# Sums of squares taken from TensorE to VectorE, and reciprocal roots moved earlier in ScalarE's queue

### What does this kernel compute?

```python
D_MODEL = 1024; SEQ = 2048; EPS = 1e-6; D_FF = 2816

def rms_norm(x, g=None):
    y = x * lax.rsqrt(jnp.mean(x * x, axis=-1, keepdims=True) + EPS)
    return y if g is None else y * g

def conv_ffn(xn, w_up, conv_w, conv_b, w_down):
    S = xn.shape[1]
    h = xn @ w_up                                     # (S, 2 * D_FF)
    hp = jnp.pad(h, ((0, 0), (CONV_WIDTH - 1, 0), (0, 0)))
    hc = conv_b
    for j in range(CONV_WIDTH):
        hc = hc + hp[:, j:j + S] * conv_w[j]
    g, u = jnp.split(hc, 2, axis=-1)
    return (jax.nn.silu(g) * u) @ w_down

def reference(x, ...):
    for layer in range(2):
        if layer == 0:
            h = retention(rms_norm(x, a_norm_pre), a_w_in, a_w_out)
            x = x + rms_norm(h, a_norm_post)
        else:
            # keys and values from rms_norm(x, kv_norm) @ w_kv
            h = diff_attention(rms_norm(x, b_norm_pre), ...)
            x = x + rms_norm(h, b_norm_post)
        h = conv_ffn(rms_norm(x, ffn_norm_pre[layer]), ...)
        x = x + rms_norm(h, ffn_norm_post[layer])
    return x
```

### Which lines change?

It has two parts. In the retention the reciprocal root of ranges 2 and 3 is issued by ScalarE ahead of the sum of squares (`sqj`) of chunks 4 and 5 and not at their end, and range 3 has a buffer of its own, so that it no longer waits for the normalization of range 2. In the feed-forward networks VectorE adds up the squares of the eight down-projection chunks of a range in `rstd_p` (f32; the last sum is written as bf16 over the last square), and one matmul sums the result over the partitions. The matmul for the last group of a half is issued after the first eight matmuls of what follows. The roots for the norm of the next ranges are issued by ScalarE after the second square of the second range instead of the fourth, and after group 8 instead of 9. A square's buffer is released by the engine that read it.

```diff
@@ -162,6 +162,11 @@
     wv_f = buf("wv_f", BIG + 32 * KB, [8, 512], F32)
     wg_f = buf("wg_f", X1, [8, 512], F32)
     rstd_a = misc("rstd_a", [512], F32)
+    rstd_a3 = buf("rstd_a3", O + 118 * KB, [512], F32)
+
+    def root_at(r):
+        return rstd_a3 if r == 3 else rstd_a
+
     xs = xr
     yT = [buf(f"yT{r}", BIG + r * 16 * KB, [16, 512], BF16) for r in range(NR)]
 
@@ -519,12 +524,12 @@
 
         def root(r):
             act.wait_ge(a_stat.sem, a_stat[r, 7])
-            if r > 0:
+            if 0 < r < 3:
                 act.wait_ge(a_xn.sem, a_xn[r - 1, 7])
             act.preload_act_table_set("natural_log_exp_and_others")
-            act.activation(out=rstd_a, in_=PS(2 if r else 7), func=AF.Ln, bias=epsb, scale=1.0).then_inc(*a_ln.inc(r))
+            act.activation(out=root_at(r), in_=PS(2 if r else 7), func=AF.Ln, bias=epsb, scale=1.0).then_inc(*a_ln.inc(r))
             act.wait_ge(a_ln.sem, a_ln[r])
-            act.activation(out=rstd_a, in_=rstd_a, func=AF.Exp, scale=-0.5).then_inc(*a_rs.inc(r))
+            act.activation(out=root_at(r), in_=root_at(r), func=AF.Exp, scale=-0.5).then_inc(*a_rs.inc(r))
             if r > 0:
                 act.preload_act_table_set("silu_and_others")
 
@@ -594,6 +599,8 @@
                 silu(i + 1)
             if r is not None:
                 square(r, 6)
+            if i in (4, 5):
+                root(STAT_AT[i])
             act.wait_ge(a_o.sem, a_o[i])
             if i > 0:
                 act.wait_ge(a_ms.sem, a_ms[i - 1])
@@ -606,8 +613,6 @@
             for w, j in first + second:
                 if j == 3:
                     cast_q(w)
-            if i in (4, 5):
-                root(STAT_AT[i])
         act.wait_ge(a_tr.sem, a_tr["last"])
         yT_out(63)
 
@@ -620,7 +625,7 @@
                     dve.wait_ge(a_cast_a.sem, a_cast_a["g", 1])
             for c in range(c0, c1):
                 dve.scalar_tensor_tensor(out=xn_r[r][:, c, :], in0=xs[r][:, c, :], scalar=gain(0, c),
-                                         in1=rstd_a, op0=ALU.mult, op1=ALU.mult).then_inc(*a_xn.inc((r, c)))
+                                         in1=root_at(r), op0=ALU.mult, op1=ALU.mult).then_inc(*a_xn.inc((r, c)))
 
         def rot(u, j):
             r = u % 4
@@ -859,7 +864,8 @@
             for i, (dc, rr) in enumerate(self.order[1]):
                 self.sqk += [("d", 1, dc, rr)] + ([] if self.first else self.next_after(i))
             self.sq = ev_of(prev and prev.sq, n + "sq", self.sqk)
-            self.stat = ev_of(prev and prev.stat, n + "stat", self.sqk)
+            self.stat = ev_of(prev and prev.stat, n + "stat", [k for k in self.sqk if not self.added(k)])
+            self.dsum = ev_on(prev.dsum if prev else a_sTb, [("d", hf, dc, rr) for hf in range(2) for dc, rr in self.order[hf]])
             self.ln = ev_of(prev and prev.ln, n + "ln", RNG)
             self.rs = ev_of(prev and prev.rs, n + "rs", RNG)
             self.xn = ev_of(prev and prev.xn, n + "xn", rc)
@@ -882,6 +888,10 @@
             self.pn = ev_of(prev and prev.pn, n + "pn", rc)
             self.xd = ev_of(prev and prev.xd, n + "xd", [k for k in rc if self.by_dve(*k)])
             self.xp = ev_of(prev and prev.xp, n + "xp", [k for k in rc if not self.by_dve(*k)])
+
+        def added(self, k):
+
+            return k[0] == "d" and k[2] < 7
 
         def by_dve(self, r, c):
             return c % 3 == 2 or (self.first and r == 3)
@@ -983,10 +993,27 @@
             pe.wait_ge(self.sq.sem, self.sq[key])
             pe.matmul(PS(bank), lhsT=ones_bf, rhs=self.sqf[i % 6], start=first, stop=last).then_inc(*self.stat.inc(key))
 
+        def dve_sum(self, dve, hf, i):
+
+            dc, rr = self.order[hf][i]
+            n = self.sqk.index(("d", hf, dc, rr))
+            sq, total = self.sqf[n % 6], self.rstd_p[rr]
+            dve.wait_ge(self.sq.sem, self.sq["d", hf, dc, rr])
+            if dc == 0:
+                if hf == 1:
+                    dve.wait_ge(self.pn.sem, self.pn[rr, 7])
+                dve.tensor_copy(out=total, in_=sq).then_inc(*self.dsum.inc(("d", hf, dc, rr)))
+            else:
+                dve.wait_ge(self.dsum.sem, self.dsum["d", hf, dc - 1, rr])
+                dve.tensor_tensor(out=sq if dc == 7 else total, in0=total, in1=sq, op=ALU.add).then_inc(*self.dsum.inc(("d", hf, dc, rr)))
+
         def pe_down_stats(self, pe, hf, i):
 
             dc, rr = self.order[hf][i]
-            self.pe_stat(pe, ("d", hf, dc, rr), 6 + rr, dc == 0, dc == 7)
+            if dc == 7:
+                key = ("d", hf, 7, rr)
+                pe.wait_ge(self.dsum.sem, self.dsum[key])
+                pe.matmul(PS(6 + rr), lhsT=ones_bf, rhs=self.sqf[self.sqk.index(key) % 6], start=True, stop=True).then_inc(*self.stat.inc(key))
             if hf == 0:
                 for r, c in self.pre_after(i):
                     if (r, c) == (3, 0):
@@ -1035,6 +1062,8 @@
                                     pe.wait_ge(self.xn.sem, self.xn[hf * 2 + rr, kc])
                                 m = pe.matmul(PS(bb + rr), lhsT=self.wu[ws][:, kc, j * 128:(j + 1) * 128], rhs=self.xnv(rr)[:, kc, :],
                                               start=(kc == 0), stop=(kc == 7))
+                            if (hf, fc, j, rr) == (1, 0, 0, 0):
+                                self.pe_down_stats(pe, 0, 15)
                             if (hf, fc, j, rr) == (0, 0, 0, 0):
                                 if self.first:
                                     c3_pe_stat(pe, 7)
@@ -1076,12 +1105,17 @@
                         pe.wait_ge(self.sq.sem, self.sq["d", hf, d5, r5])
                     down(i, range(22)).then_inc(*self.dn.inc((hf, dc, rr)))
                     self.pe_down_stats(pe, hf, i - 1)
-                self.pe_down_stats(pe, hf, 15)
+            if self.first:
+                self.pe_down_stats(pe, 1, 15)
 
         def act_sq(self, act, key, src):
             i = self.sqk.index(key)
             if i >= 6:
-                act.wait_ge(self.stat.sem, self.stat.base + i - 5)
+                k = self.sqk[i - 6]
+                if self.added(k):
+                    act.wait_ge(self.dsum.sem, self.dsum[k])
+                else:
+                    act.wait_ge(self.stat.sem, self.stat[k])
             act.activation(out=self.sqf[i % 6], in_=src, func=AF.Square).then_inc(*self.sq.inc(key))
 
         def act_rstd(self, act, r):
@@ -1146,16 +1180,16 @@
                     if hf == 0:
                         for r, c in self.pre_after(i):
                             self.act_sq(act, (r, c), xr[r][:, c, :])
-                            if (r, c) == (3, 3):
+                            if (r, c) == (3, 1):
                                 self.act_rstd(act, 2)
-                    if hf == 0 and i == 9:
+                    if hf == 0 and i == 8:
                         self.act_rstd(act, 3)
                     if hf == 1 and not self.first:
                         for key in self.next_after(i):
                             self.act_sq(act, key, xr[key[1]][:, key[2], :])
-                            if key == ("n", 1, 3):
+                            if key == ("n", 1, 1):
                                 self.act_next(act, 0)
-                        if i == 9:
+                        if i == 8:
                             self.act_next(act, 1)
                     if self.first and (hf, i) == (1, 12):
                         self.act_post(act, 1, 0)
@@ -1240,8 +1274,10 @@
                             W.dve_chunk(dve, 3, c)
                     self.dve_taps(dve, 0, fc, j)
             self.dve_edge(dve)
-            self.dve_xn(dve, 2)
-            self.dve_xn(dve, 3)
+            for i in range(16):
+                self.dve_sum(dve, 0, i)
+                if i in (5, 10):
+                    self.dve_xn(dve, 2 + i // 10)
 
             self.dve_prs(dve, 1)
             for c in range(4):
@@ -1261,9 +1297,13 @@
                 if fc < 10:
                     self.dve_post(dve, 0, fc - 2)
             if self.first:
+                for i in range(12):
+                    self.dve_sum(dve, 1, i)
                 self.dve_prs(dve, 2)
-                for c in range(8):
-                    self.dve_post(dve, 2, c)
+                for i in range(12, 16):
+                    for c in (2 * i - 24, 2 * i - 23):
+                        self.dve_post(dve, 2, c)
+                    self.dve_sum(dve, 1, i)
                 self.dve_prs(dve, 3)
                 for c in range(9):
                     if c < 8:
@@ -1273,8 +1313,10 @@
                         dve.wait_ge(self.pn.sem, self.pn[3, c - 1])
                         dve.tensor_tensor(out=xr[3][:, c - 1, :], in0=self.hb[1][:, c - 1, :], in1=xr[3][:, c - 1, :], op=ALU.add).then_inc(*self.xd.inc((3, c - 1)))
             else:
-                for r in (0, 1):
-                    Bd_norm(dve, r)
+                for i in range(16):
+                    self.dve_sum(dve, 1, i)
```

(4 more changed lines are left out.)

### Where does the old version spend its time?

How to read it: one execution, slowest core, us unless ns; L and a number is a source line. 1 busy time by engine, 2 the same in 40 slices (tenths; PEclk the granted TensorE clock), 3 DMA queues, 4 the chain that set the end, 5 groups by cost and what they waited for, 6 DMA issues and landing times.

```text
span 2240.3 us, 35917 instructions; the slowest of 8 cores (2227.2 to 2240.3 us)
## 1 busy us (share of the span) xinstructions
PE 2056.6 (92%) x11533; PEld 983.1 (44%) x11533; DVE 1160.6 (52%) x1903; ACT 1113.6 (50%) x1685; POOL 802.0 (36%) x818
## 2 busy tenths in 40 slices
PE   4779999999999989999999978898998999999997
PEld 1334444444444434444444444455554444444443
DVE  2455545451377731996154345645363776158823
ACT  3545656664455543444332364566786555334432
POOL 3324444441234320553131135453464433035411
PEclk9899999999999999999999989899999999999998
DMA  9223030324214453244523323122121344434642
GB/s 275 63 29 49 11 48 11 48 42 72 76 38 86 76 91 59 49 85 72 105 40 48 48 34 49 30 36 38 29 39 28 68 76 76 81 79 74 128 79 87
DMA packets 61986, 142.81 MB, mean 64 GB/s; under 512 B 3952, under 2 KB 18544, under 8 KB 61808
## 3 DMA queue, kind: packets, MB, share of 16 engines
q0 software_dynamic: 43584, 106.05, 29.3%
q1 hardware_dynamic: 18224, 34.47, 4.9%
HBM read 238.16 MB, written 8.39 MB: 110 GB/s over the span
## 4 chain that ended last, share of the span: by engine, by line
PE 75%; DVE 9%; issue 6%; DMA 4%; ACT 3%; POOL 2%; SPq 1%; DVEq 0%; ACTq 0%; POOLq 0%
PE psum L1036 21%; PE psum L1049 12%; PE psum L1778 5%; PE psum L728 5%; PE psum L437 5%; PE psum L411 4%; PE psum L424 4%; PE psum L1555 3%; PE psum L1766 3%; PE psum L1808 3%; PE psum L1544 2%; DMA wd<-w_down 2%; DVE of L1888 2%; DVE of L1885 1%; PE psum L984 1%
## 5 line engine op out<-in xcount | busy, mean ns | idle before, releaser
L1036 PE MATMUL psum<-xnh,wu 128*128 128x512 bf16 x2816 | 613.3, 380 | 7.6 <-DMA wu<-w_up 5.7
L1036 PEld LDWEIGHTS psum<-xnh,wu 128*128 128x128 bf16 x2816 | 275.3, 98 | 344.5 <-issue 17.5
L1862 ACT ACTIVATE pT<-psum 128x1024 bf16<-128x1024 f32 (+1 forms) x288 | 267.3, 978 | 134.3 <-PE psum L1766 131.7
L964 POOL TENSOR_TENSOR mT<-sgf,acc 128x1024 bf16<-128x1024 bf16 x88 | 192.9, 2192 | 314.4 <-DVE acc L1230 314.4
L1049 PE MATMUL psum<-mT,wd 128*128 128x512 bf16 x1320 | 296.7, 381 | 3.8 <-DMA wd<-w_down 3.8
L1128 ACT ACTIVATE acc<-psum,small 128x1022 f32<-128x1022 f32 (+1 forms) x176 | 210.1, 1202 | 101.9 <-PE psum L1036 76.0
L1227 DVE SCALAR_TENSOR_TENSOR acc<-psum,small,acc 128x1023 f32<-128x1023 f32 x176 | 225.6, 1282 | 65.7 <-ACT acc L1128 56.3
L1230 DVE SCALAR_TENSOR_TENSOR acc<-psum,small,acc 128x1022 f32<-128x1022 f32 x176 | 225.6, 1282 | 18.4
L1778 PE MATMUL psum<-vaug,pT 128*128 128x129 bf16 x2112 | 186.2, 230 | 32.4 <-DVE of L1888 17.4
L1049 PEld LDWEIGHTS psum<-mT,wd 128*128 128x128 bf16 x1320 | 129.4, 98 | 162.5 <-issue 11.3
L1778 PEld LDWEIGHTS psum<-vaug,pT 128*128 128x128 bf16 x2112 | 134.5, 102 | 99.2 <-issue 88.4
(11 more groups left out here) (202 smaller groups left out, 2721.4 us busy)
## 6 DMA issues: line engine op xcount, KB each, us to landing
wu<-w_up POOLq DMA_DIRECT2D x88, 512.0 KB, 5.6
wd<-w_down POOLq DMA_DIRECT2D x30, 704.0 KB, 7.2
x<-xT SPq DMA_DIRECT2D x4, 2048.0 KB, 19.3
xs<-xT SPq DMA_DIRECT2D x4, 2048.0 KB, 11.0
ring<-b_w_q_blocks POOLq DMA_DIRECT2D x32, 256.0 KB, 3.8
ring<-b_w_out_blocks POOLq DMA_DIRECT2D x27, 256.0 KB, 3.9
wvg<-a_w_in POOLq DMA_DIRECT2D x6, 1024.0 KB, 12.2
ring<-w_k_blocks POOLq DMA_DIRECT2D x16, 256.0 KB, 4.2
```

The source lines that it names most:

```text
L964: pool.tensor_tensor(out=self.mT[:, fc, :], in0=self.sgf[fc % 2], in1=self.acc[fc % 2][1], op=ALU.mult).then_inc(*self.m.inc((hf, fc)))
L1036: m = pe.matmul(PS(bb + rr), lhsT=self.wu[ws][:, kc, j * 128:(j + 1) * 128], rhs=self.xnv(rr)[:, kc, :], start=(kc == 0), stop=(kc == 7))
L1862: act.activation(out=pT[s % 3][:, :, w:512], in_=psum[:, s % 2 * 1024:s % 2 * 1024 + 1024].rearrange("p (a b) -> p a b", a=2)[:, :, w:512] ...
```

### How fast was the old version?

| what | value |
|---|---|
| time, median of 3 runs | 2243.76 us (2242.39 to 2243.86) |
| time of the profiled execution | 2241.96 us |
| its span, slowest core (all: 2227.2 to 2240.3) | 2240.3 us |
| PE busy | 2056.6 us, 92% |
| DVE, ACT, POOL busy | 1160.6 (52%), 1113.6 (50%), 802.0 (36%) us |
| chain that ended last | PE 75%, DVE 9%, issue 6%, DMA 4%, ACT 3%, POOL 2% |
| mean granted clock of TensorE | 0.972 |
| statistics matmuls of the two networks, L984 | 128 of 128x512 |
| down-projection matmuls, L1049 | 1320 recorded of 128x512, 296.7 us |
| idle of PE until ACT sqf L1085 before L984 | 9.6 us in 8 waits, longest 1.2 |
| down weights, wd | 704 KB each, median 7.2 us from issue to landing |

### What was expected?

TensorE was taken to set the pace in the down-projections. The terms 11.8 + 8.5 + 2 + 4 - 4 - 2 gave 20.3 us less, 2223.5 us, expected between 2213 and 2234 us.

### Did it help?

Run time went down by 1.4%.

The changed kernel takes 2212.16 us (median of 4 runs, 2206.23 to 2216.07), the kernel before 2243.81 us in the same comparison: ratio 0.9856, 95% interval 0.9842 to 0.9869, 31.6 us less. The profiled execution took 2209.74 us, its slowest core 2208.2 us (before: 2240.3). Executions in which one die of the chip showed a lower clock and a longer time than the other are left out of all medians and ratios.

What follows compares the result with a forecast made beforehand.

Steps and rivals of the forecast that it cites:

- The retention: Retention: PE waits 4.2 and 6.2 us for roots; earlier roots credited 4 of 10.4 us, as the sum of squares queues later.
- The networks' roots: Down-projections: three statistics-matmul waits for the next norm's root, 8.8 us, should vanish as ScalarE reaches it earlier; 8.5 us credited.
- The matmuls: Down-projections: 56 of 64 statistics matmuls over squares go away, 0.21 us each, 11.8 us, nearly all on the path.
- given back to the weight transfers: Down-projections: weights already end five waits, 3.8 us; with groups closer together they end more, 4 us given back.
- Two waits for squares: Start of the last down-projection and end of the first network: PE's waits for squares go, 2 us gained.
- VectorE's additions in the chains: Chains from last group to post-norm root, twice between halves and once at kernel end: one addition each, about 2 us lost.
- The feared other side: Four down-projections: VectorE holds additions, square buffers fill, evictions stop; 7 us each, 28 us, 2251 us; slower chance 0.03.

### Why was the prediction right in direction and too small?

The forecast was 20.3 us less; 31.6 us were measured. The direction was right, and so was the price of the matmuls that go away. Three terms of the sum were too small: the waits for roots in the retention and in the networks, which were priced at their own length, and what the matmuls bring, from which too much was taken back for the weight transfers.

1. **The main cause of the gain is the earlier roots, not the additions.** Undoing both root moves and keeping VectorE's sums costs 22.7 us of the 31.6 (ratio to the kernel before 0.9957 against 0.9856; 21.0 us by the stretches that hold the roots). Undoing the sums, and with them the later issue of the last matmul of a half, and keeping the root moves costs 11.9 us by the ratios and 10.9 us by the stretches. The two amounts by the stretches add up to 31.9 us.

2. **The step that failed: a wait was priced at its own length.** The prediction credited 8.5 us for three waits of PE for a root in the down-projections and 4 us net in the retention. It left out what the wait does to the work behind it. Before, the granted clock in the stretch of the retention that holds its two root waits was 0.82 of full speed; with the roots moved it was 1.00, and the stretch shrank from 28.4 to 20.8 us. With the roots at their old places, and matmuls without use put in front of the five waits, so that only the idling was gone, this stretch lost 3.5 us and the three down-projection halves 4.5 us, 7.9 us in all. On one core a group of 22 matmuls took 7.45 us behind an idle wait of 3.1 us and 4.91 us behind a filled one; over all cores 15 of 24 such waits had slow matmuls behind them, and none of the filled ones. The page of the Trainium skill "TensorE: Matmul & The Clock Gate", under "What's actually happening", has an idle TensorE at 1.2 GHz and a busy one at 2.4 GHz; by that, the trace agrees (granted clock of the retention's stretch 0.77 with idle waits, 1.00 with filled ones, on one core). The same page of the Trainium skill, under "Terms", puts the penalty at the time at the low clock times one half. The filling took away 18.7 us of low clock in these four stretches, which by that makes an estimate of 9.3 us; 7.9 us were measured, and 4.1 us of the low clock lay in waits, where nothing runs.

3. **The retention, 4 us predicted, 7.6 us measured.** That the later sum of squares gives much of it back was right: of the root waits of 10.4 us PE lost 8.0, but waited 2.5 us longer for normalized inputs (10.7 us over the span after 8.2) and 1.2 us longer for normalized outputs (8.0 after 6.8), and the gaps of the stretch shrank by 5.0 us. The remaining 2.6 us are the lower clock. The separate buffer alone brings 2.1 us of the 7.6, the place in the queue 5.5 us on top of it.

4. **The networks' roots, 8.5 us predicted, 12.1 us measured** with only these put back: 9.1 us of waits, close to the 8.5, and 3.0 us of slow matmuls behind them.

5. **The matmuls, 11.8 us, were right.** 56 fewer matmuls at 0.216 us are 12.1 us, nearly all on the path: seven groups of 22 now run in 33.2 us with nothing between them.

6. **A second step that failed: given back to the weight transfers, 4 us predicted, 0.6 us measured** (2.9 us of waits before, 3.5 us after, mean of eight cores; 3.0 us with the sums back on TensorE). The prediction took waits that exist as a sign that the transfers were at their limit. The median load landed in 7.2 us, and two groups last 9.5 us even without statistics, and by these two numbers they had room; that was not tried by itself.

7. **Two waits for squares that go against VectorE's additions in the chains, 2 us each way: 0 us predicted, a loss of 0.6 us measured.** It is what is left of the 10.9 us after 12.1 us of matmuls and 0.6 us of weights. The parts did not come as forecast. On the mean of the eight cores PE waited 9.8 us for squares before and 9.0 us for squares and sums after: on the slowest core, of the eight waits of 1.2 us, the one at the start of the last down-projection went and three at the ends of halves shrank to 0.3 us, the end of network 1 among them; but three at the starts grew to 1.7 us, a new one of 1.5 us came, and the last one of the kernel, now for VectorE's last sum, is 2.5 us. And the additions delay the convolutions that VectorE makes next: the waits for them went from 2.0 to 4.0 us (2.5 us with the sums back on TensorE). It shows in the stages behind: the up-projections of the second halves are 1.9 and 1.6 us longer, the projections 0.7 us.

8. **The feared other side did not come.** The prediction's way to a slower kernel was that additions queue up in VectorE, square buffers fill and evictions stop, 7 us in each down-projection. VectorE was idle 170.7 us ahead of its additions, waiting for squares; of the waits of PE for a square ahead of a down group one of 1.5 us is seen, and every down-projection half became shorter.

Taken by the measured sizes the sum would have been 12.1 - 0.6 - 0.6 + 12.1 + 7.6 = 30.6 us. Of the 10.3 us by which it is above the forecast the slower matmuls are 5.6 us (2.6 and 3.0), the weights 3.4 us, and the rest is in small differences of the terms.

### What carries over to other kernels?

Price a wait of TensorE of some microseconds with its length and what the matmuls behind it cost at the lower clock; read the next group's duration beside the wait, it is in the same timeline. In the kernel before, eight matmuls took 3.08 and 3.27 us behind waits of 4.2 and 6.2 us, where 1.89 us is the rule. Read it on several cores: behind waits of 2.9 us in the down-projections 13 of 24 had slow matmuls behind them, about 0.9 us a wait on the mean. When a reduction over chunks and partitions ends in TensorE, let an engine with idle time add the chunks first, if its queue has nothing that waits long ahead of the additions. A root or another small result that TensorE waits for belongs as early in its engine's queue as its inputs allow, and for that it may need a buffer of its own.

### What did the runs show of the hardware that was not expected?

Work without use made the kernel faster. 60 matmuls of 384 columns and 39 of 512 columns, put where TensorE had nothing to do, took the kernel from 2235.09 us to 2224.63 us (medians; ratios 0.9957 and 0.9915). The granted clock of one core was 1.00 in a stretch where it had been 0.77. With most of the idle time gone, by earlier roots, it was 2212.16 us, so the filling is a measurement and not the remedy.
